# State-space stage of a hybrid decoder step: Toeplitz taps through DRAM rows, next block's work ahead of this block's outputs

### What is the reference?

```python
def ssm_mixer(u, h0, lam, b, c, d_skip, log_step, w_glu, b_glu):
    step = exp(log_step)
    a = exp(lam * step)                    # complex, per group and state
    b_bar = (a - 1) / lam * b
    h[t] = a * h[t - 1] + b_bar @ u[t]     # from h0 for the sample, 0 for the prompt
    y = real(c @ h) + d_skip * u
    g = gelu(y)
    return g * sigmoid(g @ w_glu + b_glu), h[last]

def mem_kv(mem, g_in, w_kv, k_g):          # for both layers
    kv = rms_norm(mem, g_in) @ w_kv
    return rms_norm(k), v

x += mixer(rms_norm(x)); x += mem_attn(rms_norm(x), mk, mv, w_q, w_o); x += swiglu(rms_norm(x), w_in, w_out)
```

### What does the change do?

- The Toeplitz blocks: the taps Kp of a half go to a DRAM tensor with one transfer, and one transfer reads them back as eight overlapping rows, in place of eight SBUF-to-SBUF transfers. The order of the steps in U, and of QB, is turned round to fit. The blocks are written once the taps of the block before are used, no longer after all its Y.
- The order: Q, W and K of block k+1 all come ahead of Y of block k on TensorE; `v_unorm`, `v_qb`, `v_ca` of k+1 ahead of `v_states` of k on VectorE; ScalarE's order to match. Four PSUM banks are kept for W, and ScalarE copies the last column of W.
- The start: the first 3 x GP columns of the parameters in a transfer of their own, the input U in eight transfers of ScalarE's queue in place of one of SyncE's, and the rotation powers without a squaring in each step.
- Weights: the second GLU unit gets a place in mK1 and is loaded early; slot 4 is reused one unit sooner from the output projection on, so that the memory query weights of layer 1 land in another slot with a gate of its own; the layer-1 memory keys and values shift by one place in the attention; the last SwiGLU splits its units three ahead instead of two, with two more places for high parts.

```diff
-        HI_AT = [4096, 6144, 18112, 18112 + UNIT, 18112 + 2 * UNIT]
+        HI_AT = [4096, 6144, 18112, 18112 + UNIT, 18112 + 2 * UNIT, 28352, 28352 + UNIT]
...
             if key == ("wo", 0):
-                last_use |= {s: n - 0.5 for s in range(4, 9)}
+                last_use |= {s: n - 0.5 for s in range(5, 9)} | {4: n - 1.5}
...
-                if 2 <= j <= 5:
-                    item("mkT", l, j - 2)
+                if turned_by(l, j) is not None:
+                    item("mkT", l, turned_by(l, j))
...
+        held.update(range(4, 8))
         plan_four("W", 0)
...
             if k + 1 < NB:
                 plan_half(0, 5 + k // 2, k % 2)
                 plan_four("Q", k + 1)
-            plan_four("Y", k, (0, 1))
-            if k + 1 < NB:
                 plan_four("W", k + 1)
-            plan_four("Y", k, (2, 3))
-            if k + 1 < NB:
                 plan_four("K", k + 1)
+            plan_four("Y", k)
...
-            for j in range(5):
-                k = 1 << j
...
-                L.cmul(Rr[:, :, h + k:h + 2 * k], Ri[:, :, h + k:h + 2 * k], Rr[:, :, h:h + k], Ri[:, :, h:h + k],
-                       cs_.unsqueeze(2).to_broadcast([P, GP, k]), sn.unsqueeze(2).to_broadcast([P, GP, k]), w, w2)
-                square_rotation(L)
+            for k in (1, 2, 4, 8, 16):
+                n = min(k, h - 1 - k)
...
+                L.cmul(Rr[:, :, h + k + 1:h + k + 1 + n], Ri[:, :, h + k + 1:h + k + 1 + n], Rr[:, :, h + 1:h + 1 + n],
+                       Ri[:, :, h + 1:h + 1 + n], *last, w, w2)
...
+        def load_u(e):
+            u_ = U.rearrange("p g n -> p (g n)")
+            for s in range(CH):
+                r = CH - 1 - s
+                e.dma_start(u_[GC * r:GC * r + GC], a["xu"][GC * s:GC * s + GC]).then_inc(S("ld_u"), 16)
...
+        def send_taps(sp, k):
+            for hf in range(2):
+                sp.wait_ge(S("taps_ready"), 2 * k + hf + 1)
+                sp.dma_start(tap_rows[k][hf], Kp[hf]).then_inc(S(f"taps_sent{hf}"), 16)
+
         def toeplitz(sp, k):
+            send_taps(sp, k)
             for hf in range(2):
-                sp.wait_ge(S("taps_ready"), 2 * k + hf + 1)
-                if hf == 0 and k > 0:
-                    landed(sp, ("Y", k - 1, 3))
-                if hf == 0 and k == 0:
+                sp.wait_ge(S(f"taps_sent{hf}"), 16 * (k + 1))
+                if k > 0:
+                    sp.wait_ge(S("taps_used"), 2 * k)
+                elif hf == 0:
                     sp.wait_ge(S("bbar_ready"), 1)
-                for s in range(CH):
-                    c = (CH - 1 - s) * GC
-                    sp.dma_start(Tt[GC * s:GC * s + GC, 8 * hf:8 * hf + 8, :],
-                                 Kp[hf][:, :, c:c + P]).then_inc(S(f"toep{hf}"), 16)
+                rows = tap_rows[k][hf]
+                steps = bass.AP(rows.tensor, 0, [[GC, CH], [8 * 15 * GC, GC], [15 * GC, 8], [1, P]])
+                sp.dma_start(Tt[:, 8 * hf:8 * hf + 8, :], steps).then_inc(S(f"toep{hf}"), 16)
...
@@ vector
             for k in range(NB):
-                v_states(L, k)
                 if k + 1 < NB:
                     v_unorm(L, k + 1)
                     v_qb(L, k + 1)
                     v_ca(L, k + 1)
+                v_states(L, k)
+                if k + 1 < NB:
                     v_inputs(L, k + 1)
...
@@ tensor
                     pe_q(pe, k + 1)
-                pe_y_taps(pe, k, 0)
-                if k + 1 < NB:
                     pe_w(pe, k + 1)
-                pe_y_states(pe, k, 0)
-                pe_y_taps(pe, k, 1)
-                pe_y_states(pe, k, 1)
-                if k + 1 < NB:
                     pe_k(pe, k + 1)
+                for i2 in range(2):
+                    pe_y_taps(pe, k, i2)
+                for i2 in range(2):
+                    pe_y_states(pe, k, i2)
```

More of the change, by code:

```diff
@@ L217, in hybrid_step @@
                 hi_last[hi_no[n]] = n
+                continue
+            if UNITS[n] in (("fi", 1, 0), ("fi", 1, 1)):
+                hi_no[n], hi_before[n] = 5 + UNITS[n][2], None
                 continue
@@ L228, in hybrid_step @@
         last_use = {0: -3, 1: -2, 9: -1}
-        turns = [0] * len(SLOT_AT)
+        turns = [0] * (len(SLOT_AT) + 1)
         for n, key in enumerate(UNITS):
@@ L240, in hybrid_step, with slot @@
             last_use[s], turns[s] = n, turns[s] + 1
+        glu_raw, glu_low = [nc.alloc_sbuf_tensor_at(name, [P, UNIT], dt, offset=at["mK1"])[:]
+                            for name, dt in (("glu_raw", F32), ("glu_low", F32R))]
+        def slot(s, words, r=False):
+            if s == len(SLOT_AT):
+                return (glu_low if r else glu_raw)[:, 0:words]
+            return A(SLOT_AT[s], words, r=r)
         def raw(n, kt=KT):
-            return A(SLOT_AT[slot_no[n]], UNIT, "p (k c) -> p k c", k=kt)
+            return slot(slot_no[n], UNIT).rearrange("p (k c) -> p k c", k=kt)
         def w_hi(n, kt=KT):
@@ L248, in w_lo @@
         def w_lo(n, kt=KT):
-            return A(SLOT_AT[slot_no[n]], UNIT, "p (k c) -> p k c", r=True, k=kt)
+            return slot(slot_no[n], UNIT, r=True).rearrange("p (k c) -> p k c", k=kt)
         def tiles_of(n):
@@ L261, in hybrid_step, with item @@
         held, uses, turn_of, filled_no = set(), [0] * 8, [0], [0]
-        def item(*key):
-            while turn_of[0] % 8 in held:
+        def item(*key, bank=None):
+            if bank is None:
+                while turn_of[0] % 8 in held:
+                    turn_of[0] += 1
+                bank = turn_of[0] % 8
                 turn_of[0] += 1
-            bank = turn_of[0] % 8
-            turn_of[0] += 1
             items[key] = bank + 8 * uses[bank]
@@ L496, in a_split @@
                 unit_used(L.e, LAST_KV)
+            elif hi_no[n] >= 5:
+                await_full(L.e, (("ss", 1), ("so", 1))[hi_no[n] - 5])
             else:
@@ L538, in load_unit @@
             words = tiles_of(n) * UC
-            sp.dma_start(A(SLOT_AT[slot_no[n]], words), a["wstream"][n][:, 0:words]) \
+            sp.dma_start(slot(slot_no[n], words), a["wstream"][n][:, 0:words]) \
               .then_inc(S(f"w_full{slot_no[n]}"), 16)
@@ L614, in pe_kv @@
             filled(("kv", l, j, c), ins)
-            if c and 2 <= j <= 5:
-                i = j - 2
+            i = turned_by(l, j)
+            if c and i is not None:
                 pe.wait_ge(S("mk_ready"), 4 * l + i + 1)
@@ L646, in a_kv @@
                           "mk_ready" if d else None)
-            if c and 2 <= j <= 5:
-                key = ("mkT", l, j - 2)
+            i = turned_by(l, j)
+            if c and i is not None:
+                key = ("mkT", l, i)
                 b = full(L, key)
                 for d in range(2):
-                    ins = s.activation(mKT[l][:, 2 * (j - 2) + d], b[:, NM * d:NM * d + NM], ACT.Copy,
+                    ins = s.activation(mKT[l][:, 2 * i + d], b[:, NM * d:NM * d + NM], ACT.Copy,
                                        scale=gk[:, 2 * l + d:2 * l + d + 1])
@@ L964, in v_rotations @@
             L.did(nc.vector.memset(Ri[:, :, h:h + 1], 0.0))
-            for j in range(5):
-                k = 1 << j
-                w = tA[:, 0:k * GP].rearrange("p (g n) -> p g n", g=GP)
-                w2 = tB[:, 0:k * GP].rearrange("p (g n) -> p g n", g=GP)
-                L.cmul(Rr[:, :, h + k:h + 2 * k], Ri[:, :, h + k:h + 2 * k], Rr[:, :, h:h + k], Ri[:, :, h:h + k],
-                       cs_.unsqueeze(2).to_broadcast([P, GP, k]), sn.unsqueeze(2).to_broadcast([P, GP, k]), w, w2)
-                square_rotation(L)
-                if j == 2:
-                    between()
-            L.settle()
-            L.did(nc.vector.memset(st[:, 42:43], 0.0), "half_turned")
+            L.cp(Rr[:, :, h + 1], cs_)
+            L.cp(Ri[:, :, h + 1], sn, dep=False)
+            for k in (1, 2, 4, 8, 16):
+                n = min(k, h - 1 - k)
+                w = tA[:, 0:n * GP].rearrange("p (g n) -> p g n", g=GP)
+                w2 = tB[:, 0:n * GP].rearrange("p (g n) -> p g n", g=GP)
+                last = [x[:, :, h + k].unsqueeze(2).to_broadcast([P, GP, n]) for x in (Rr, Ri)]
+                L.settle()
+                L.cmul(Rr[:, :, h + k + 1:h + k + 1 + n], Ri[:, :, h + k + 1:h + k + 1 + n], Rr[:, :, h + 1:h + 1 + n],
+                       Ri[:, :, h + 1:h + 1 + n], *last, w, w2)
+                if k == 4:
+                    between()
+            r, i = Rr[:, :, h + h // 2], Ri[:, :, h + h // 2]
+            L.tt(t1, r, r, ALU.mult)
+            L.tt(t2, i, i, ALU.mult, dep=False)
+            L.stt(sn, r, 2.0, i, ALU.mult, ALU.mult)
+            L.tt(cs_, t1, t2, ALU.subtract, sem="half_turned")
         def a_mirror(L):
@@ L1030, in v_qb @@
             shape = [P, BG, n, GC]
-            ar, a_sum, a_dif = [x[:, n:0:-1, gs].rearrange("p t g -> p g t").unsqueeze(3).to_broadcast(shape)
+            ar, a_sum, a_dif = [x[:, 1:CH, gs].rearrange("p t g -> p g t").unsqueeze(3).to_broadcast(shape)
```

(92 more changed lines are left out.)

43 lines of the change are left out of this document (23 added, 20 removed).

### What did one profiled run look like?

How to read it: one execution, slowest core, us unless ns; L and a number is a source line. 1 busy time by engine, 2 the same in 40 slices (tenths; PEclk the granted TensorE clock), 3 DMA queues, 4 the chain that set the end, 5 groups by cost and what they waited for, 6 DMA issues and landing times.

```text
span 1012.4 us, 15625 instructions; the slowest of 8 cores (1000.9 to 1012.4 us)
## 1 busy us (share of the span) xinstructions
PE 907.0 (90%) x6281; PEld 841.0 (83%) x6281; DVE 589.7 (58%) x1061; ACT 449.0 (44%) x729; POOL 99.2 (10%) x139
## 2 busy tenths in 40 slices
PE   4879986897977899999999999899998988579998
PEld 4768875797955899999999999899877768379998
DVE  7998884355573365555554345666332235648984
ACT  4543332443542353333332324534357246548773
POOL 2011221100130500000000000000011000620000
PEclk9978776777989999999999999899999998789999
DMA  9614645732310334433345445635563149548991
GB/s 284 175 46 85 147 92 105 234 132 84 125 42 1 111 124 135 150 132 125 125 140 198 132 144 166 209 125 183 184 234 125 44 144 322 205 168 280 340 347 47
DMA packets 32256, 156.67 MB, mean 155 GB/s; under 512 B 4272, under 2 KB 12960, under 8 KB 15700
## 3 DMA queue, kind: packets, MB, share of 16 engines
q1 hardware_dynamic: 29296, 141.38, 42.9%
q0 software_dynamic: 2576, 12.16, 3.6%
q10 hardware_dynamic: 312, 2.13, 0.8%
HBM read 146.75 MB, written 4.72 MB: 150 GB/s over the span
## 4 chain that ended last, share of the span: by engine, by line
PE 72%; DVE 16%; ACT 4%; issue 3%; DMA 2%; SPq 1%; POOL 1%; DVEq 0%; ACTq 0%; POOLq 0%
PE ps L528 17%; PE ps L530 17%; PE ps L529 17%; PE ps L613 8%; DVE arena L807 6%; PE ps L2016 3%; DVE round L507 3%; ACT round L501 2%; PE ps L1645 2%; PE ps L1276 1%; DVE xT L807 1%; DVE arena L820 1%; DMA arena<-y_rows,token_at 1%; SPq L1266 1%; PE ps L1220 1%
## 5 line engine op out<-in xcount | busy, mean ns | idle before, releaser
L528 PE MATMUL ps<-round,round 128*128 128x356 f32 (+4 forms) x1240 | 394.7, 318 | 27.7 <-DVE round L507 18.0
L530 PE MATMUL ps<-round,round 128*128 128x356 f32 (+4 forms) x1240 | 389.9, 314 | 0.0
L529 PE MATMUL ps<-round,round 128*128 128x356 f32 (+4 forms) x1240 | 389.9, 314 | 0.0
L507 DVE TENSOR_TENSOR round<-arena,round 128x2048 fp32r<-128x2048 f32 (+1 forms) x100 | 224.5, 2248 | 141.7 <-ACT round L501 141.2
L528 PEld LDWEIGHTS ps<-round,round 128*128 128x128 f32 (+3 forms) x1240 | 224.8, 181 | 34.8 <-DVE round L507 20.1
L501 ACT ACTIVATE round<-arena 128x2048 fp32r<-128x2048 f32 (+1 forms) x108 | 202.7, 1878 | 107.8 <-PE ps L530 98.4
L529 PEld LDWEIGHTS ps<-round,round 128*128 128x128 f32 (+3 forms) x1240 | 224.7, 181 | 3.1
L530 PEld LDWEIGHTS ps<-round,round 128*128 128x128 f32 (+3 forms) x1240 | 225.1, 181 | 2.6
L613 PE MATMUL ps<-arena 128*128 128x256 f32 x512 | 125.1, 405 | 13.9 <-ACT arena L559 12.9
L613 PEld LDWEIGHTS ps<-arena 128*128 128x128 f32 x512 | 102.5, 203 | 31.3 <-issue 14.5
L807 DVE TENSOR_TENSOR arena<-arena 128x32 f32<-128x32 f32 (+9 forms) x204 | 101.7, 523 | 21.7 <-ACT arena L1454 10.6
(11 more groups left out here) (318 smaller groups left out, 888.1 us busy)
## 6 DMA issues: line engine op xcount, KB each, us to landing
arena<-in_wstream SPq DMA_DIRECT2D x116, 1024.0 KB, 5.7
arena<-in_wstream SPq DMA_DIRECT2D x8, 768.0 KB, 6.2
arena<-arena SPq DMA_DIRECT2D x64, 64.0 KB, 3.2
arena<-in_xu SPq DMA_DIRECT2D x1, 2112.0 KB, 17.9
y_rows<-arena ACTq DMA_DIRECT2D x4, 520.0 KB
arena<-in_memT SPq DMA_DIRECT2D x2, 1024.0 KB, 7.2
arena<-in_ckT POOLq DMA_DIRECT2D x2, 1024.0 KB, 9.7
arena<-in_cv POOLq DMA_DIRECT2D x2, 1024.0 KB, 13.9
```

What stands on the lines that cost most here:

```text
L507: nc.vector.tensor_tensor(w_lo(n)[:, 0:t], raw(n)[:, 0:t], w_hi(n)[:, 0:t].bitcast(F32), ALU.subtract) \
L528: t.matmul(out, hi1, hi2, start=start, stop=False)
L529: t.matmul(out, hi1, lo2, start=False, stop=False)
L530: return t.matmul(out, lo1, hi2, start=False, stop=stop)
```

### How fast was the old version?

| what | value |
|---|---|
| time, median of 3 runs | 1015.55 us (1012.97 to 1015.64) |
| the profiled execution's own time | 1014.15 us |
| its span on the slowest core (core 3) | 1012.4 us |
| spans of the 8 cores | 1000.9 to 1012.4 us |
| TensorE matmuls busy | 907.0 us, 90% |
| VectorE busy | 589.7 us, 58% |
| ScalarE busy | 449.0 us, 44% |
| mean granted TensorE clock, core 3 | 0.926 of full speed |
| HBM traffic | 150 GB/s over the span |

### What was predicted before the run?

Up to 200 us the kernel was taken as bound by a loop between VectorE and TensorE. Gains of 8 + 6 + 4 + 3 + 3 = 24 us, less 2 us for U, gave 993.5 us, range 983 to 1007.

### Faster or slower?

Slower: a run takes 0.74% more time than it did.

The changed kernel takes 1022.33 us (median of 14 runs) against 1014.38 us for the kernel before, timed beside it (median of 14 runs). The ratio is 1.0074, with a 95% interval from 1.0044 to 1.0104. The kernel became slower by 0.7%, where 993.5 us and a gain of 2% were forecast. (Each of these kernels has executions in which the cores of one die are granted a lower clock and the time is longer; ratios leave these out, medians of all runs do not.)

A forecast was written before the change was run, and what follows sets the result against it.

The forecast's parts named there:

- a line for this: First microseconds: U's transfers share them with the memory's, for which TensorE already waits 12.9 us; 2 us taken off the gain.
- The Toeplitz blocks: Toeplitz transfers: two out and two back take 7 to 9 us, mostly under other work; some 8 of 9.4 us go.
- The order of the blocks: Block loop: next matrices ahead of the scan give VectorE work; about 6 of TensorE's 7.5 us for turned matrices go.
- The start without U: First C matrices: simpler rotation powers and earlier parameters take about 4 of the 6.1 us TensorE waits.
- The GLU stage: Second GLU unit loaded early: takes some 3 of the 6.2 us for which TensorE waits for a split weight.
- Layer 1 and the last feed-forward part: Query weights in another slot and deeper prefetch at the end: 3 us together.
- The gather: TensorE's 3.4 us wait for the gather: left out, since a Y that ends earlier moves it along.
- The strongest way to a slower kernel: Later Y, first kv delayed by U, saved time met as gather waits: nothing won, 4 us lost, about 1019 us; slower 0.05.

### Why was the prediction wrong?

The prediction was 993.5 us (983 to 1007), 2% faster, with a chance of 0.90 for faster; the kernel takes 1022.3 us against 1014.4, a ratio of 1.0074.

**The main cause: the input U, loaded in eight early transfers of 16 partitions each.** The kernel before loads U (2.1 MB) in one transfer of 128 partitions in SyncE's queue, behind the memory and the first weight unit. The changed kernel loads it in eight, which ScalarE issues first of all. From 2 to 22 us the transfer engines are busy throughout in both, and move 304 GB/s before but 152 after:

```profile
2.00:22.00 20.00, 9.10 (x32) 7.69 (x33) 15.22 (x73) 7.25 (x11) 4.01 (x5) 1.00 0.99 304
```

```profile
2.00:22.00 20.00, 0.00 (x0) 0.00 (x0) 12.42 (x68) 0.00 (x0) 1.41 (x3) 1.00 1.03 152
```

(The first is the kernel before, the second the changed one: busy us of the engines, granted clock, share of the transfer engines, GB/s.) The memory lands at 25.3 us instead of 8.2:

```profile
ACT L559 <- DMA arena<-in_memT: 8.2, 1, 8.2
```

```profile
ACT L578 <- DMA arena<-in_memT: 25.3, 1, 25.3
```

The first weight unit is late too, and TensorE's first matmul comes 17.5 us later (30.7 against 13.2, median of the cores). With this part alone put into the kernel before, the time rose by 16 to 19 us (ratio 1.0184, 1.0118 to 1.0249). With these eight transfers moved behind the memory in the changed kernel, the ratio to the kernel before fell from 1.0106, timed again beside it, to 0.9965. With one transfer at the old place a single run took 996.2 us; its input was in the wrong order, its work of the same size.

The sum had a line for this and gave it 2 us. That is the step that failed most: it saw that U would share the first microseconds with the memory, but the 2 us had no working from U's bytes or the rate, and nothing was said of the form of the transfers. Two things were missed. Issued as early in one transfer, U left the rate at 278 GB/s and TensorE started at 21.6 us; the eight narrow ones took it down to 152 GB/s and the start to 32.4. And the late start is not hidden behind VectorE, although VectorE's work fills most of the first 70 us of the kernel before: VectorE needs the memory's mean square, which TensorE forms after its first unit, and stood idle 17.8 us for it.

```profile
DVE st L599 <- PE ps L593: 17.8, 1, 17.8
```

Of the delay 15.0 of 17.5 us are still there at the first K matmul.

The Trainium skill, "SBUF — State Buffer", section "Door 1: The DMA port swizzle", says that a transfer's bandwidth depends on how many of the 16 SBUF ports its partitions reach, and gives 104 GB/s for partitions 0 to 15 against 328 for all 128, both for transfers of 1 MiB. The trace agrees in direction: 152 GB/s while the eight transfers, of 264 KB each, share the engines with others, 278 with U in one early transfer. That it is the ports and not the number of transfers was not isolated here.

**The Toeplitz blocks: 8 us forecast, about 2 found.** The prediction held that the last block took 15 us because SyncE issues sixteen transfers one after another, and that two out and two back would take 7 to 9. The issue did shrink, from 10.9 us for sixteen transfers to 1.95 us for both reads, but from the first issue to the last landing the 1 MB still takes 14.8 us (174.8 to 189.6) where it took 15.1 (161.8 to 176.9), and the two transfers out come on top. TensorE's wait for it is 7.5 us against 9.4. The issue was not the only limit: from 170 to 172 us of the kernel before (the first line), between the gathers and the load of xT, the transfer engines were already busy for 0.79 of the time. Early in the reads of the changed kernel (177 to 180 us, the second line), all traffic came to 123 GB/s:

```profile
170.00:172.00 2.00, 1.81 (x9) 1.81 (x10) 0.00 (x0) 0.00 (x0) 0.00 (x0) 0.50 0.79 90
```

```profile
177.00:180.00 3.00, 2.05 (x32) 1.77 (x28) 0.84 (x3) 1.93 (x4) 0.00 (x0) 0.81 0.61 123
```

The pieces are 512 bytes long in both forms, and the rate of such pieces is the likelier limit; this was read from the traces and not tried by itself. In the last block the load of xT (1.4 MB), issued right behind the reads, shares the engines too. Nor was most of the wait hidden, as the prediction had it from K of block 3 coming before Y of block 2: block 3 has no Q, W and K of a next block to cover it, and its blocks may be written only when the taps of block 2 are used (174.7 us).

The Trainium skill, "DMA: Bandwidth & Descriptors", section "Rules for kernel authors", says that the slowest dimension of the access patterns sets how many of the 16 engines a transfer uses, and that an outermost dimension under 16 confines it. The read's source has an outermost dimension of 8. The share of 0.61 from 177 to 180 us doesn't contradict that, but no run here shows it.

**The order of the blocks: 6 us forecast, mostly turned into other waits.** The prediction held that with the next block's matrices ahead of the scan TensorE would hardly wait for them. These waits (7.5 us) did fall to 2.3. In their place came 3.0 us for ScalarE's copies of the turned matrices, now next before W, and 3.4 us of issue (1.0 before). VectorE, for its part, waited 8.1 us for W before (the first line), and now waits 11.5 us for Y of the block before and for ScalarE's copy of W's last column:

```profile
DVE arena L807 <- PE ps L1233: 8.1, 3, 3.0
```

```profile
DVE arena L827 <- PE ps L1349: 7.2, 3, 3.4
DVE arena L827 <- ACT arena L1144: 4.3, 3, 1.9
```

From the first K matmul to the last on a Toeplitz block, the block stage with both terms, it took 106.9 us before and 102.4 after, by the medians of the cores: 4 us won where 14 were forecast. Half of that is work put off: in the new order both halves of the last Y's state matmuls come after that point, 4.5 us of them (the second line), where it was one half before, 2.3 us (the first):

```profile
179.30 2.26 PE ps L1290 x32
```

```profile
193.27 4.52 PE ps L1349 x64
```

VectorE and TensorE were both near their load there (from 100 to 150 us of the kernel before busy for 44 and 45 of the 50), so a gap closed on one opened on another.

**The start without U: 4 us forecast, about 3 found.** The prediction took 4 of the 6.1 us for which TensorE waited for the first C matrices, for simpler rotation powers and earlier parameters. With U back in one transfer the first K matmul came at 67.9 us, against 70.9 before, and that wait was 2.8 us. In the changed kernel as timed the first parameters were not earlier, as U held them up too: VectorE started at 7.2 us instead of 4.3.

**The GLU stage: 3 us forecast from loading its second weight unit early, 7 found.** From the turning of y to the memory scores the median core took 95.0 us before and 87.7 after. Of these 7.3 us, 3.2 are the wait for the split weight (6.2 us, now 0.7 and 2.3 on y's low part), so that this term was sized rightly. Most of the rest is the wait for the gathered y, 3.4 us in the profile's core before and 1.0 to 4.2 over the eight, and none on any core after.

Behind that, by the traces, lies a line of the change that neither its description nor the prediction names: SyncE now waits until all rows of y are in (`sp.wait_ge(S("y_in"), 16 * 3 * NB)`) and only then issues the next weight units. Before, four such loads were issued from 186.0 us on, beside the last gather, the transfer engines were busy for 0.99 of the time from 190 to 200 us, and the gather took 9.7 us:

```profile
190.19 9.68 DMA arena<-y_rows,token_at
```

After, the last gather was issued at 206.4 us and was in by 210.6, when SyncE went on, with the units behind it from 212.6. This was read from the traces; the line was not taken out by itself.

**Layer 1 and the last feed-forward part: 3 us forecast, from the query weights in another slot and splitting further ahead; about 2 found**, from the spans behind the first memory scores (720.2 us against 718.0, medians), which is within what the clock moves them.

**The gather** was left out of the sum, as a Y that ends earlier moves it along. Its wait of 3.4 us went away, by the traces because the new wait of SyncE keeps the weight loads off the transfer engines meanwhile, and not because Y ends earlier. The 2.2 us by which the stretch from the last Toeplitz matmul to the turning of y grew (15.2 us before, 17.4 after) are the state matmuls put off above.

**The forecast for the other side.** The strongest way to a slower kernel did name the right thing, a first kv held up by U, at 1019 us; slower was given a chance of 0.05. That its time lies 3 us from the measured one is luck: it had nothing won and 4 us lost, where about 14 were won and 17.5 lost.

So the sum reads: 24 us forecast for the rest, about 14 found, some 3 of them from a line that the forecast did not have; 2 us forecast for U, 17 found. The clock bears on the size as well: with U's eight transfers moved behind the memory, the rest is worth 5 us between cores at 0.93 to 0.94 of the full clock and at most 10 us between cores at 0.95 or more.

### What carries over to other kernels?

The first microseconds belong to whatever the first matmul needs; price what is put ahead of it by its bytes and the rate. A load that is wanted later should be issued behind it, even when another engine's queue is free, and in one transfer over all 128 partitions rather than in slices of 16. Before putting a transfer's time down to the issuing engine, look how busy the transfer engines are meanwhile: at 0.79, as here, fewer issues can save little. And where two engines that feed each other are near full load, reordering moves waits from one to the next; count the new waits that the order makes before booking the old ones as gain.

### What did the runs show of the hardware?

Eight early transfers of 16 partitions (264 KB each) pulled the rate of all traffic from 304 to 152 GB/s at a busy share of 1.0; the same bytes in one transfer of 128 partitions, issued as early, left 278 GB/s. Of the first 40 us of the 16 transfer engines, U's packets took 36.2% in eight transfers and 19.7% in one. A second queue gave no rate of its own: with U alone in ScalarE's, the memory in SyncE's landed at 16.9 us instead of 9.6.

Granted clocks come in steps that pairs of cores share. In one run of the changed kernel cores 0, 1, 6 and 7 had 0.957 to 0.967 and spanned 992 to 999 us, and cores 2 to 5 had 0.909 to 0.914 and spanned 1024 to 1028. One such step, 0.91 to 0.93, is worth about 12 us here, more than the whole measured effect of this change, so that spans of cores at like clock tell more than the slowest core's time.
